# One step of a two-layer diffusion transformer with experts: where the last expert sums are merged, and x scaled before it is turned

## The chip, the cores and the metric

The kernel runs on one core of a Trainium2 chip. The metric is the device time of one execution in microseconds; three runs of the kernel before gave 1192.93 to 1195.01 us, median 1194.34 us. The engines of the core work on their own instruction streams and meet only at semaphores: TensorE (PE, and PEld for its weight loads), VectorE (DVE), ScalarE (ACT), GpSimd (POOL), and SyncE (SP), which here only asks for transfers.

## The reference

384 tokens of width 1024 (128 context tokens, 256 latent ones) go through two layers. Each layer is

```
x = x + g1 * mixer(rms_norm(x, norm1) * (1 + scale1) + shift1)
x = x + g2 * moe  (rms_norm(x, norm2) * (1 + scale2) + shift2)

rms_norm(x, g) = x * rsqrt(mean(x * x) + 1e-6) * g
```

Shift, scale and gate come from a linear map of the condition (context and latent tokens have their own). The mixer is windowed attention beside a convolution module, both from one input projection. The moe picks, for every token, 2 of 16 experts (width 512); an expert is `(silu(h @ w_gate) * (h @ w_up)) @ w_down`, and a token's two results are summed with its weights. After the second layer one more rms_norm, with `final_norm`, gives the outputs `y_prompt` and `y_sample`; the keys and values of the context tokens are outputs too. All of it is float32.

## The kernel before, in words

The tokens are three tiles of 128 (`NT = 3`: tile 0 is context, 1 and 2 are latent). x stays in SBUF as `x_tok`, 128 tokens by 1024 columns for each tile, and is worked on by half rows of 512 columns. The order of each engine's work is written out by hand in one program per engine; every hand-over is a semaphore, and PSUM has eight banks whose uses are counted in a table (`bank_table`).

**A norm.** It stands in four places before a product (`n1` and `n2` in each layer) and once at the end. ScalarE squares each half row of x with a running sum, and a square root gives `rms` (`square_half`, L1369 to L1377). VectorE takes the reciprocal `rstd` and scales a 128x128 identity with it, which gives `diag` (`root_out`, L1893 and L1896). TensorE multiplies four 128x128 blocks of a half row by `diag` (`turn_x`, L802): x comes out scaled and turned, channels on partitions. ScalarE and VectorE each apply shift and scale to one of a tile's two halves (`modulate`, L1387 and L1905) and write `hT` (first norm) or `h2T` (second norm).

**The experts.** Expert weights come in megabyte chunks through two sets of six slots (`ring`, `second`), asked for by SyncE in order as slots come free. The first six experts' rows go to memory and are gathered by GpSimd's indirect transfers. From the seventh on, an expert's rows are laid back onto tokens by TensorE (`back`, L878 and L879): six half rows of sums in banks 0, 1, 4 and 7. VectorE adds expert e's sums, with the token's weight, to `nat` while TensorE is in expert e + 1 (`add_rows`, L1963): tiles 0 and 1 before its product `hid` (L1939: silu of the gate product times the up product), tile 2 after it. `hid` is turned by TensorE (L838), and the down product (L853) follows.

**The last expert, 15.** GpSimd waits until VectorE has added a tile of expert 14, multiplies the tile of `nat` by the gate `g2b` (L1848) and adds it to x (L1850), 128x1024 each, tile by tile. Expert 15's sums are added to x by VectorE without `nat`: one instruction from PSUM times weight times gate into `routed` (L1915), one that adds `routed` to x (L1919), for six half rows (`add_routed`). The root of tile 0 comes after tiles 0 and 1, the others after tile 2. ScalarE squares all six half rows in this order, and only then modulates for the next layer. TensorE fills some of its waits there with products that nobody reads (`stay_busy`, L756). qkv's first product of the next layer (L907) needs tile 0 modulated; the turns of tile 2 stand between qkv's first and second product.

**The last norm.** For tiles 0 and 1 GpSimd multiplies x by the norm's weight `fnormb` (L1854) and ScalarE by `rstd` (L1731); for tile 2 VectorE does both in two half rows (L2437). ScalarE's queue asks for the output transfers (L1734, L1746).

`hT` and `nat` each have one place in SBUF, and other tiles lie over them at other times (`g2b` and `routed` over `hT`, for one).

## Time and profile before

| what | value |
|---|---|
| median of three runs | 1194.34 us |
| the profiled execution | 1193.36 us, of which the span from first to last instruction is 1191.6 us |
| granted TensorE clock, mean | 0.978 of full speed |
| PE busy | 1096.3 us (92%) |
| DVE busy | 639.9 us (54%) |
| ACT busy | 454.3 us (38%) |
| POOL busy | 70.9 us (6%) |
| HBM read and written | 316.54 MB and 8.95 MB |

Busy time counts an engine as busy while an instruction is in it; a busy TensorE is not one at its peak, since its matmuls overlap. A float32 matmul appears as two records. The two layers take turns of the same stages: in the span the first layer ends about 600 us, the second at the end. The chain in the page is followed back from the last instruction: at each step to what released it.

### The profile page before, as it was taken

The page shows a single profiled execution, that of the slowest core. Times are in us where ns is not written, and L with a number is a line of the kernel's source. Part 1 is how long each engine was busy: PE and PEld are TensorE (multiplying, and loading weights), DVE is VectorE, ACT ScalarE, POOL GpSimd, SP SyncE. Part 2 cuts the span into 40 slices and gives each one's busy share as a digit, 9 for nine tenths or more (in the row PEclk, how much of TensorE's full clock was granted, in tenths as well). Part 3 has the DMA queues.
Part 4 walks back from the last instruction along what each step waited for, and adds up shares of the span by engine and source line. Part 5 has one row for each costly group of instructions (what it writes and reads, how often), then busy time and mean ns, then how long its engine had stood idle before and what let it go on. Part 6 is the DMA issues. An engine that isn't in the chain of part 4 may idle for free.

```text
span 1191.6 us, 18071 instructions
## 1 busy us (share of the span) xinstructions
PE 1096.3 (92%) x6379; PEld 756.0 (63%) x6380; DVE 639.9 (54%) x1270; ACT 454.3 (38%) x815; POOL 70.9 (6%) x84
## 2 busy tenths in 40 slices
PE   3999889999998999899989988999999999999993
PEld 1799667768873444555469967775987554445551
DVE  0466899876550002554464779997647000245456
ACT  2434666454431122122254265765333221112224
POOL 2000000000100000100230000000001000000006
PEclk9999999999998999899999998999999999999996
DMA  7833655633598999999943364554117999999971
GB/s 305 293 111 126 246 211 203 219 109 109 206 409 340 391 382 418 416 420 421 389 151 107 124 224 170 212 213 177 38 60 295 355 410 424 419 418 419 422 326 54
DMA packets 84821, 319.94 MB, mean 268 GB/s; under 512 B 9409, under 2 KB 41569, under 8 KB 53452
## 3 DMA queue, kind: packets, MB, share of 16 engines
q1 hardware_dynamic: 77104, 302.25, 65.4%
q10 hardware_dynamic: 4428, 9.30, 2.1%
q0 software_dynamic: 3200, 7.26, 1.6%
q8 instruction: 49, 0.80, 0.3%
q14 instruction: 40, 0.33, 0.1%
HBM read 316.54 MB, written 8.95 MB: 273 GB/s over the span
## 4 chain that ended last, share of the span: by engine, by line
PE 59%; DVE 22%; DMA 10%; issue 6%; ACT 2%; DVEq 1%; POOL 0%; SPq 0%; POOLq 0%; ACTq 0%
PE ps L820 10%; PE ps L853 9%; DVE conv L2088 7%; PE ps L823 6%; PE ps L907 5%; PE ps L959 3%; PE ps L960 3%; PE ps L961 3%; PE ps L1173 3%; DMA back_rows<-expert_rows,row_at 3%; DMA ring<-in_w_in 2%; DMA ring<-in_w_e_up 2%; DMA ring<-in_w_ada 2%; DVE w_lo L2104 2%; PE ps L1081 2%
## 5 line engine op out<-in xcount | busy, mean ns | idle before, releaser
L1939 DVE TENSOR_TENSOR hid<-silu,ps 128x256 f32<-128x256 f32 (+1 forms) x32 | 14.8, 463 | 229.7 <-PE ps L820 117.9
L2088 DVE SCALAR_TENSOR_TENSOR conv<-ub,dw,conv 128x414 f32<-128x414 f32 x240 | 137.1, 644 | 0.1
L961 PE MATMUL ps<-h_hi,w_lo 128*128 128x384 f32 x384 | 130.1, 339 | 0.0
L820 PE MATMUL ps<-second,xgT 128*64 128x256 f32 x896 | 106.5, 386 | 4.1 <-issue 4.0
L820 PEld LDWEIGHTS ps<-second,xgT 128*64 128x64 f32 x896 | 65.8, 138 | 45.8 <-issue 20.8
L959 PE MATMUL ps<-h_hi,gate_hi 128*128 128x384 f32 x256 | 90.4, 353 | 0.3 <-DVE w_lo L2104 0.3
L1963 DVE SCALAR_TENSOR_TENSOR nat<-ps,weight,nat 128x512 f32<-128x512 f32 x96 | 66.2, 745 | 41.8 <-PE ps L879 41.8
L960 PE MATMUL ps<-h_lower,gate_hi 128*128 128x384 f32 x256 | 86.9, 339 | 0.0
L961 PEld LDWEIGHTS ps<-h_hi,w_lo 128*128 128x128 f32 x384 | 73.0, 190 | 0.0
L1405 ACT ACTIVATE hidT<-ps 128x256 f32<-128x256 f32 (+1 forms) x32 | 13.4, 417 | 153.4 <-PE ps L838 153.4
L853 PE MATMUL ps<-ring,hidT 128*64 128x512 f32 (+1 forms) x256 | 70.3, 610 | 1.2 <-issue 0.5
L820 PE MATMUL ps<-ring,xgT 128*64 128x256 f32 x576 | 66.3, 381 | 1.5 <-DMA ring<-in_w_e_gate 1.2
L853 PE MATMUL ps<-second,hidT 128*64 128x512 f32 (+1 forms) x256 | 65.2, 596 | 1.2 <-issue 1.1
L907 PE MATMUL ps<-ring,hT 128*128 128x256 f32 x288 | 62.9, 379 | 0.1
L780 PE MATMUL ps<-ring,condT 128*32 128x512 f32 x384 | 49.9, 634 | 12.4 <-DMA ring<-in_w_ada 12.4
L1947 DVE TENSOR_TENSOR orow_lo<-ps,orow_hi 64x512 fp32r<-64x512 f32 (+1 forms) x40 | 27.6, 689 | 60.2 <-ACT orow_hi L1425 55.1
L820 PEld LDWEIGHTS ps<-ring,xgT 128*64 128x64 f32 x576 | 43.3, 137 | 26.1 <-issue 8.6
L907 PEld LDWEIGHTS ps<-ring,hT 128*128 128x128 f32 x288 | 54.4, 190 | 7.8 <-issue 0.5
L959 PEld LDWEIGHTS ps<-h_hi,gate_hi 128*128 128x128 f32 x256 | 49.2, 192 | 6.1 <-issue 3.6
L853 PEld LDWEIGHTS ps<-ring,hidT 128*64 128x64 f32 (+1 forms) x256 | 24.8, 150 | 39.4 <-issue 37.9
L960 PEld LDWEIGHTS ps<-h_lower,gate_hi 128*128 128x128 f32 x256 | 49.3, 193 | 0.0
L1425 ACT ACTIVATE orow_hi<-ps 64x512 fp32r<-64x512 f32 (+1 forms) x40 | 23.7, 592 | 59.8 <-PE ps L853 59.3
(292 smaller groups left out, 2050.9 us busy)
## 6 DMA issues: line engine op xcount, KB each, us to landing
ring<-in_w_ada SPq DMA_DIRECT2D x48, 1024.0 KB, 7.9
second<-in_w_e_gate SPq DMA_DIRECT2D x32, 1024.0 KB, 11.4
second<-in_w_e_up SPq DMA_DIRECT2D x32, 1024.0 KB, 12.5
ring<-in_w_e_gate SPq DMA_DIRECT2D x32, 1024.0 KB, 15.6
second<-in_w_e_down SPq DMA_DIRECT2D x32, 1024.0 KB, 15.9
ring<-in_w_e_up SPq DMA_DIRECT2D x32, 1024.0 KB, 16.0
ring<-in_w_e_down SPq DMA_DIRECT2D x32, 1024.0 KB, 13.6
ring<-in_w_in SPq DMA_DIRECT2D x30, 1024.0 KB, 9.6
```

The lines of the kernel that those rows point to most:

```text
L780: last = pe.matmul(ps[32 * j:32 * j + 32, b, :], condT[:, k, :], rows[:, j * 512:(j + 1) * 512], start=(k == 0), stop=(k == KD - 1))
L820: last = pe.matmul(ps[64 * hh:64 * hh + 64, b, 0:256], rows[:, k, 0:64], slots[at][:, o:o + 256], start=(k == 0), stop=(k == KD - 1))
L823: last = pe.matmul(ps[:, b, :], rows[:, k, :], slots[at][:, kk * 512:(kk + 1) * 512], start=(k == 0), stop=(k == KD - 1))
L853: last = pe.matmul(out, cols, slots[4 + part][:, o:o + 512], start=(k == 0), stop=(k == KE - 1))
L907: last = pe.matmul(ps[:, b, 0:256], hT[:, k, t * P:(t + 1) * P], ring[slot_of(l, "qkv", c, 0)][:, k * 256:(k + 1) * 256], start=(k == 0), ...
L959: pe.matmul(ps[:, b, 0:T], upper, hi[:, k, 0:T], start=(k == 0), stop=False)
L960: pe.matmul(ps[:, b, 0:T], upper, lower_rhs(k), start=False, stop=False)
L961: last = pe.matmul(ps[:, b, 0:T], lower[:, o:o + P], hi[:, k, 0:T], start=False, stop=(k == k_tiles - 1))
L1173: last = pe.matmul(ps[:, b, 0:HALF], part[:, t, k * P:(k + 1) * P], place[:, t, half_at * HALF:(half_at + 1) * HALF], start=(i == 0), stop ...
L1947: dve.tensor_tensor(orow_lo[a:z, o:o + 512], ps[a:z, 5 + h, :], orow_hi[a:z, o:o + 512].bitcast(F32), ALU.subtract).then_inc(fr[5 + h], 1)
L1963: dve.scalar_tensor_tensor(sums, ps[:, b, :], weight[:, t, bass.ds(at, 1)], sums, ALU.mult, ALU.add).then_inc(fr[b], 1)
L2088: dve.scalar_tensor_tensor(conv[:, i, :], src, w, conv[:, i, :], ALU.mult, ALU.add).then_inc(tapped, 1)
```

## The change

- **Sums.** `nat` now takes expert sums up to expert 13 only. GpSimd merges `nat` into x as soon as a tile of expert 13 is added. VectorE adds expert 14's sums straight to x (`add_late`, two instructions for a half row) during expert 15, in the places where it added them to `nat`; each tile waits for GpSimd's merge of that tile. Expert 15's sums follow them (`add_last`).
- **Order at the end of a layer.** VectorE adds three half rows, takes the root of tile 0, adds two, takes the root of tile 1; then, if a layer follows, modulates tile 0 of that layer, adds the last half row and modulates tile 1. ScalarE modulates tile 0 after it has squared tile 1, ahead of tile 2's squares, and tile 1 after those. The first norm of layer 1 uses other banks (2, 3, 4, 7, 0, 1) so that it does not need those of the last sums.
- **Turn.** `root_out` multiplies the tile's two half rows of x by `rstd` into `normed_x` instead of building `diag`; `turn_x` transposes those blocks with the identity. This holds for all four places before a product.
- **Last norm.** VectorE multiplies all three tiles by `rstd` and `fnormb`, in half rows, tile 0 ahead of tile 2's root, then 2, then 1; GpSimd and ScalarE no longer take part. Tile 0 goes out in one transfer, tiles 2 and 1 in two each.
- **Places.** `hT` and `nat` swap their places from layer to layer, with all that lies over them (`home[l]`), so that layer 1's `hT` can be written while layer 0's gate and `routed` are still read. This is only names in the other lines of the diff, which are left out below.

```diff
-        layers.append(take(PRE_USES + (NEXT_USES if l + 1 < DEPTH else [])))
+        stages = PRE_USES if l == 0 else [("n1", [2, 3, 4, 7, 0, 1])] + PRE_USES[1:]
+        layers.append(take(stages + (NEXT_USES if l + 1 < DEPTH else [])))
...
@@ turn_x (TensorE) @@
-                pe.wait_ge(diag_r, (2 * l + which) * NT + (t + 1))
+                pe.wait_ge(normed_r, (2 * l + which) * (2 * NT) + (i + 1))
                 for k in range(4):
-                    last = pe.matmul(ps[:, b, k * P:(k + 1) * P], x[:, t, (4 * h + k) * P:(4 * h + k + 1) * P], diag[:, t, :],
-                                     start=True, stop=True)
+                    last = pe.transpose(ps[:, b, k * P:(k + 1) * P], normed_x[:, t, (4 * h + k) * P:(4 * h + k + 1) * P], ident[:])
...
@@ ScalarE, end of a layer @@
                 for i in range(2 * NT):
                     act.wait_ge(x_r, l * (4 * NT) + (2 * NT + i + 1))
                     square_half(2 * l + 2, BY_TILE, i)
-                    if l == DEPTH - 1 and i == 3:
-                        y_tile(0)
+                    if l + 1 < DEPTH and i == 3:
+                        act.wait_ge(mod_r, l * 2 + 3)
+                        modulate("n1", 0, 0, l + 1)
+                if l + 1 < DEPTH:
+                    modulate("n1", 0, 1, l + 1)
...
@@ GpSimd @@
                     for b, u in SUM_BANKS[2 * t:2 * t + 2]:
-                        pool.wait_ge(freed[b], expert_use(b, l, NE - 2) + (u + 1))
+                        pool.wait_ge(freed[b], expert_use(b, l, NE - 3) + (u + 1))
...
-            pool.wait_ge(fn_in, 16)
-            for t in range(NT - 1):
-                pool.wait_ge(rms_r, 2 * DEPTH * NT + (t + 1))
-                pool.tensor_tensor(x[:, t, :], x[:, t, :], fnormb[:], ALU.mult).then_inc(y_scaled, 1)
...
@@ VectorE, root_out @@
-                    dve.tensor_scalar(diag[:, t, :], ident[:], rstd[:, t:t + 1], None, ALU.mult).then_inc(diag_r, 1)
+                    for h in range(2):
+                        row = slice(h * 512, (h + 1) * 512)
+                        dve.tensor_scalar(normed_x[:, t, row], x[:, t, row], rstd[:, t:t + 1], None, ALU.mult).then_inc(normed_r, 1)
...
@@ VectorE @@
+            def add_late(tiles):
                 for t in tiles:
+                    dve.wait_ge(x_merged, l * (2 * NT) + 2 * t + 2)
+                    add_routed(full, freed, lambda b: expert_use(b, l, NE - 2), NE - 2, x_late, [(t, 0), (t, 1)])
+
+            def add_last(halves, signal):
+
+                for t, h in halves:
+                    dve.wait_ge(x_late, l * (2 * NT) + (2 * t + h + 1))
+                    add_routed(full, freed, lambda b: expert_use(b, l, NE - 1), NE - 1, signal, [(t, h)])
...
@@ VectorE, one expert; the same again for tile 2 after hidden @@
-                        add_rows(full, freed, lambda b: expert_use(b, l, before_e), before_e, range(0, 2), before_e == GATHERED)
+                        if e == NE - 1:
+                            add_late(range(0, 2))
+                        else:
+                            add_rows(full, freed, lambda b: expert_use(b, l, before_e), before_e, range(0, 2), before_e == GATHERED)
                         hidden(full, freed, lambda b: expert_use(b, l, e), expert_use(4, l, e) - 1, small)
...
@@ VectorE, end of a layer @@
+                def y_rows(t):
+                    dve.wait_ge(fn_in, 16)
+                    for h in range(2):
+                        half_row = slice(h * 512, (h + 1) * 512)
+                        dve.scalar_tensor_tensor(x[:, t, half_row], x[:, t, half_row], rstd[:, t:t + 1], fnormb[:, half_row],
+                                                 ALU.mult, ALU.mult).then_inc(y_r, 1)
...
-                    last_rows(x_r)
+                    last_lo()
+                    add_last([(0, 0), (0, 1), (1, 0)], x_r)
                     root_out(2 * l + 2, 0)
-                    last_tile(x_r)
+                    add_last([(1, 1), (2, 0)], x_r)
+                    root_out(2 * l + 2, 1)
+                    if l + 1 < DEPTH:
+                        modulate("n1", 0, 0, l + 1)
+                        add_last([(2, 1)], x_r)
+                        modulate("n1", 0, 1, l + 1)
+                    else:
+                        add_last([(2, 1)], x_r)
+                        y_rows(0)
...
-                for t in range(1, NT):
-                    root_out(2 * l + 2, t)
+                root_out(2 * l + 2, NT - 1)
+                if l + 1 == DEPTH:
+                    y_rows(2)
+                    y_rows(1)
```

## Rows read from the trace of the kernel before

**Rows 1.** The page's chain that ended last, share of the span by engine.

```profile
PE 59%; DVE 22%; DMA 10%; issue 6%; ACT 2%; DVEq 1%; POOL 0%; SPq 0%; POOLq 0%; ACTq 0%
```

**Rows 2.** The chain in order of time: start us, us, what (records).

```profile
43.02 1.78 PE ps L802 x16
...
107.49 1.31 PE ps L985 x12
...
361.43 3.54 issue
364.97 6.31 PE ps L823 x8
...
371.50 3.44 PE ps L823 x8
```

**Rows 3.** The same chain at the end of layer 0's experts.

```profile
562.43 26.99 DMA ring<-in_w_e_up
...
592.37 0.43 DVE hid L1939
```

**Rows 4.** Stage table, layer 0's experts: busy time by engine, then clock, DMA share, GB/s.

```profile
370.00:380.00 10.00, 10.00 (x33) 3.79 (x32) 0.00 (x0) 1.57 (x3) 0.00 (x0) 0.99 0.75 247
```

**Rows 5.** TensorE's groups: line, names, shapes, count, busy us, mean ns, idle before.

```profile
L802 PE MATMUL ps<-diag,x_tok 128*128 128x128 f32 x192 | 25.3, 288 | 3.0 <-DVE diag L1896 3.0
...
L1132 PE MATMUL ps<-ident,h2T 128*128 128x128 f32 x48 | 7.3, 322 | 0.0
```

**Rows 6.** VectorE's groups of tensor_scalar from SBUF: mean ns is the second number.

```profile
L1925 DVE TENSOR_SCALAR own<-count,rank_at 128x128 f32<-128x128 f32 x60 | 13.5, 283 | 1.9 <-issue 1.3
...
L2299 DVE TENSOR_SCALAR place<-count,posf 128x384 fp32r<-128x384 f32 x12 | 5.0, 415 | 0.3 <-DVE posf L2290 0.3
```

**Rows 7.** Timeline of the layer boundary: start us, us, engine, what, idle before it.

```profile
600.65 0.75 DVE L1915 SCALAR_TENSOR_TENSOR routed<-ps,weight,g2b 128x512 f32<-128x512 f32 x1 [1.06 <-PE ps L879]
...
605.75 0.29 ACT L1377 ACTIVATE rms<-ssq,half_ms 128x1 f32<-128x1 f32 x1
...
612.67 1.36 DVE L1905 TENSOR_SCALAR hT<-ps,coef,mod 128x128 f32<-128x128 f32 x4
...
614.28 3.69 PE L907 MATMUL ps<-ring,hT 128*128 128x256 f32 x16
...
619.60 22.61 PE L907 MATMUL ps<-ring,hT 128*128 128x256 f32 x104
```

**Rows 8.** Timeline of the last layer's expert 15 and end.

```profile
1157.19 0.68 DVE L1925 TENSOR_SCALAR own<-count,rank_at 128x128 f32<-128x128 f32 x3
...
1159.39 2.72 DVE L1963 SCALAR_TENSOR_TENSOR nat<-ps,weight,nat 128x512 f32<-128x512 f32 x4 [1.52 <-PE ps L879]
...
1160.97 2.37 POOL L1848 TENSOR_TENSOR nat<-nat,g2b 128x1024 f32<-128x1024 f32 x1 [86.24 <-DVE nat L1963]
...
1163.43 0.42 DVE L1939 TENSOR_TENSOR hid<-silu,ps 128x256 f32<-128x256 f32 x1 [1.32 <-issue]
...
1171.72 0.75 DVE L1915 SCALAR_TENSOR_TENSOR routed<-ps,weight,g2b 128x512 f32<-128x512 f32 x1 [1.07 <-PE ps L879]
...
1172.93 2.68 POOL L1850 TENSOR_TENSOR x_tok<-x_tok,nat 128x1024 f32<-128x1024 f32 x1
...
1173.32 0.74 DVE L1915 SCALAR_TENSOR_TENSOR routed<-ps,weight,g2b 128x512 f32<-128x512 f32 x1
...
1174.10 2.07 DVE L1919 SCALAR_TENSOR_TENSOR x_tok<-routed,ones,x_tok 128x512 f32<-128x512 f32 x1
...
1186.27 1.41 DVE L2437 SCALAR_TENSOR_TENSOR x_tok<-x_tok,rstd,fnormb 128x512 f32<-128x512 f32 x2
...
1187.60 1.28 ACTq L1746 DMA_DIRECT2D out_y_sample<-x_tok  x2
```

**Rows 9.** Stage table, layer boundary: columns as in rows 4.

```profile
610.00:612.00 2.00, 1.74 (x8) 1.48 (x8) 1.47 (x4) 1.53 (x6) 0.00 (x0) 0.50 0.08 27
```

**Rows 10.** VectorE's timeline in expert 14 of the last layer.

```profile
1145.62 2.73 DVE L1963 SCALAR_TENSOR_TENSOR nat<-ps,weight,nat 128x512 f32<-128x512 f32 x4 [1.51 <-PE ps L879]
```

More of the change, by code:

```diff
@@ L229, in over @@
             return nc.alloc_sbuf_tensor_at(name, shape, dt, offset=start_of[first] + 4 * at)
-        place = over("place", "hT", 0, [P, NT, ROWS])
+        class Homes:
+            pass
+        home = []
+        for l in range(DEPTH):
+            h = Homes()
+            one, other = ("hT_home", "nat_home")[::1 if l % 2 == 0 else -1]
+            h.hT = over(f"hT{l}", one, 0, [P, KD, T], F32)
+            h.nat = over(f"nat{l}", other, 0, [P, NT, D], F32)
+            h.place = over(f"place{l}", one, 0, [P, NT, ROWS])
+            h.g2b = over(f"g2b{l}", one, 0, [P, 2, D], F32)
+            h.routed = over(f"routed{l}", one, 2 * D, [P, 2, 512], F32)
+            h.h_hi = over(f"h_hi{l}", other, 0, [P, KD, T])
+            h.h_lower = over(f"h_lower{l}", one, 0, [P, KD, T])
+            h.merged_hi = over(f"merged_hi{l}", other, 0, [P, KD, T])
+            h.merged_lo = over(f"merged_lo{l}", one, 0, [P, KD, T])
+            h.nat_lo = over(f"nat_lo{l}", other, 0, [P, NT, D])
+            h.xgT_odd = over(f"xgT_odd{l}", other, 0, [P, KD, P], F32)
+            h.out_rows = [over(f"out_rows{b}_{l}", other, (1 + b) * D, [P, D], F32) for b in range(2)]
+            h.back_rows = [over(f"back_rows0_{l}", "qkv", 0, [P, D], F32), over(f"back_rows1_{l}", one, 2 * D, [P, D], F32)]
+            home.append(h)
         h2T = over("h2T", "mix", 512, [P, KD, T], F32)
         g1b = over("g1b", "ub", 0, [P, 2, D], F32)
-        g2b = over("g2b", "hT", 0, [P, 2, D], F32)
         mixed = over("mixed", "probs", 0, [P, 2, 512], F32)
-        routed = over("routed", "hT", 2 * D, [P, 2, 512], F32)
         fnormb = over("fnormb", "ring0", 0, [P, D], F32)
         assert start_of["conv"] >= start_of["ub"] + 2 * D * 4
-        h_hi = over("h_hi", "nat", 0, [P, KD, T])
         h_lo = [over(f"h_lo{q}", first, 0, [P, 4, T]) for q, first in enumerate(("csq", "qT"))]
@@ L274, in build @@
         xgT = over("xgT", "probs", 0, [P, KD, P], F32)
-        xgT_odd = over("xgT_odd", "nat", 0, [P, KD, P], F32)
-        out_rows = [over(f"out_rows{b}", "nat", (1 + b) * D, [P, D], F32) for b in range(2)]
-        back_rows = [over("back_rows0", "qkv", 0, [P, D], F32), over("back_rows1", "hT", 2 * D, [P, D], F32)]
         count768 = late_over("count768", [P, ROWS])[:]
@@ L318, in build @@
         st = sb("st", [P, 2, 8])
-        diag = sb("diag", [P, NT, P])
         ssq = sb("ssq", [P, 2 * NT])
@@ L906, in qkv_product @@
                     for k in range(KD):
-                        last = pe.matmul(ps[:, b, 0:256], hT[:, k, t * P:(t + 1) * P],
+                        last = pe.matmul(ps[:, b, 0:256], home[l].hT[:, k, t * P:(t + 1) * P],
                                          ring[slot_of(l, "qkv", c, 0)][:, k * 256:(k + 1) * 256], start=(k == 0), stop=(k == KD - 1))
@@ L1223, in row_expert @@
                 def row_expert(e, before_e, in_second, turn, before_turn):
-                    gate, up, _, _, _ = row_parts(e, in_second, turn, xgT if in_second else xgT_odd)
+                    gate, up, _, _, _ = row_parts(e, in_second, turn, xgT if in_second else home[l].xgT_odd)
                     _, _, _, turn_hid, down = row_parts(before_e, not in_second, before_turn, None)
@@ L1384, in modulate @@
                 c = min(t, 1)
-                dst = hT if which == 0 else h2T
+                dst = home[l].hT if which == 0 else h2T
                 for k in range(4):
@@ L1439, in _ @@
                 act.wait_ge(mod_r, l * 2 + 1)
-                for t in range(NT):
+                for t in range(NT) if l == 0 else (NT - 1,):
                     modulate("n1", 0, t, l)
@@ L1738, in _ @@
                     square_half(2 * l + 2, BY_TILE, i)
-                    if l == DEPTH - 1 and i == 3:
-                        y_tile(0)
-            y_tile(1)
-            for h in range(2):
-                act.wait_ge(y_r, h + 1)
-                act.dma_start(A["y_sample"][0, P:2 * P, h * 512:(h + 1) * 512], x[:, NT - 1, h * 512:(h + 1) * 512]).then_inc(y_out, 16)
-            act.wait_ge(y_out, 64)
+                    if l + 1 < DEPTH and i == 3:
[3 more added lines that the diff above has]
+                    modulate("n1", 0, 1, l + 1)
+            act.wait_ge(y_r, 2)
+            act.dma_start(A["y_prompt"][0], x[:, 0, :]).then_inc(y_out, 16)
+            for i, t in enumerate((2, 1)):
+                for h in range(2):
+                    act.wait_ge(y_r, 2 * i + (h + 3))
+                    act.dma_start(A["y_sample"][0, (t - 1) * P:t * P, h * 512:(h + 1) * 512], x[:, t, h * 512:(h + 1) * 512]
+                                  ).then_inc(y_out, 16)
+            act.wait_ge(y_out, 80)
             act.wait_ge(par_in, 32 * DEPTH)
@@ L1902, in modulate @@
                 c = min(t, 1)
-                dst = hT if which == 0 else h2T
+                dst = home[l].hT if which == 0 else h2T
                 for k in range(4):
@@ L2011, in _ @@
                     coefficients(0, 0)
-                for t in range(NT):
+                for t in range(NT) if l == 0 else (NT - 1,):
                     modulate("n1", 0, t, l)
```

126 lines of the change are left out of this document (56 added, 70 removed).

## The prediction

> **What bounds the kernel now.** I read the page's chain by engine first: TensorE holds 59% of what ended last, VectorE 22% [rows 1]. Then the chain in order of time, to see where the four norms and the ends of the two expert loops lie on it. All of them do. The turns of x stand on it as 1.78 us for two (16 matmul records) with TensorE on both sides [rows 2]; the same 1.78 us stands there five times, at 43, 304, 311, 879 and 887 us. At the end of each layer the chain leaves TensorE: expert 15's products wait in VectorE's `hid`, and then everything is VectorE's: add a half row, take the root, scale, turn. Third, the weights: the load that ends layer 0's expert loop is issued at 562.43, when a slot comes free, and lands 26.99 us later, `hid` of expert 15 following at 592.37 [rows 3]. But that stream had a gap at 370 to 380 us (DMA share 0.75) [rows 4], so what TensorE gains ahead of the gap moves the stream too.
>
> The terms below are worked out on the profiled execution: span 1191.6 us, 1193.36 us with what lies around it, 0.98 us under the median of the runs, 1194.34 us. I apply the difference to the median.
>
> **Turns (gain).** Four matmuls by `diag` are 8 records (192 in 24 turns); a transpose is one record (48 for 48) at about the same length [rows 5], and 12 of them stand on the chain with 1.31 us, 0.109 each [rows 2]. So two turns cost 0.87 instead of 1.78: 0.91 less. Tiles 0 and 1 of layer 0's first norm lie beside the w_ada loads and give nothing; tile 2 lies between qkv products: 0.9. In each second norm two pairs of turns are packed between out products and logits: 1.8; the third pair would then wait for the root of tile 2, which itself comes 0.9 earlier. I take 0.9 + 1.85 + 1.85 = 4.6. Layer 0's 2.75 must pass the weight stream; it does if the gap stays, else down to 0.
>
> **Scaling before the turn (cost).** Each root is followed by two VectorE scalings of 128x512 instead of one of 128x128. From SBUF a tensor_scalar takes 283 ns at 128 columns and 415 at 384 [rows 6], 0.52 ns a column, so 0.48 at 512 and about 0.9 us for a pair, 0.65 more than `diag`. In the second norms this lies beside out products; at the layer boundary it is in the sum below.
>
> **Layer boundary, from the first add of expert 15 (T).** T is 600.65 now; qkv's first product starts at T+13.6 and its second at T+18.95 [rows 7]. After: a half is two instructions, 1.46 us a pair when nothing stalls. Now one `x_tok` add, at 602.89, takes 2.07 instead of 0.75 with GpSimd's add running beside it. The last layer's row of the same kind, at 1174.10, ends 0.56 after GpSimd's own end [rows 8]. With GpSimd done, three halves take until T+4.4; the root of tile 0 is there at T+4.1 (square to root is 1.08 after the add, [rows 7]); root and scaling end at T+5.5 and its turns at T+6.1. Two more halves, root, scaling of tile 1: T+9.4. VectorE's modulation of tile 0 (1.36, [rows 7]) ends at T+10.7, ScalarE's at T+9.5, since it now goes before the squares of tile 2. qkv starts at T+10.8, ends at T+14.4. The last half, tile 1's modulation, root and scaling of tile 2 end at T+14.5; its two turns at T+15.4: gain 3.5. Queued behind the new modulations are the squares of tile 2 on ScalarE and the last half on VectorE; both are inside these times. The new banks were last read by silu and `hid`, long before.
>
> The clock takes some back. TensorE has turns until T+6.1, nothing until T+9.1, then 0.9 us of work. Now, after 2.7 us without work, the granted clock fell to 0.50 (1.2 GHz) [rows 9], and it was up again for qkv (16 records in 3.69). After, the low stretch falls on qkv's first product: 0 to 1.85 us, I take 1.1. Net gain 2.4.
>
> **Expert 15's adds (cost, both layers).** This is the step that speaks against the change. VectorE's order is: own rows, expert 14's adds of tiles 0 and 1, `hid`, tile 2. Four adds were 2.72 us and ended 1.3 before `hid`, which TensorE's up product released [rows 8]. Now they are eight instructions, 5.84 us. Queued behind them is `hid`, behind that TensorE's turn of `hid`, down, and all that follows.
>
> In layer 1 without any collision `hid` starts at 1159.39 + 5.84 = 1165.23: 1.8 late. But GpSimd now starts 1.58 after expert 13's adds, as it does after expert 14's today (1160.97 against 1159.39), so at 1145.62 + 1.58 = 1147.20, and its six operations, 11.96 us from first to last start, run until 1161.5 [rows 8, 10]. The first `x_tok` add (1160.18) meets the last one and ends at 1162.1: `hid` at 1166.4, 3.0 late. Expert 15's own rows (1157.19) run against GpSimd's fifth operation. No row shows such a tensor_scalar against GpSimd: if it is not held, 3.0 stands; if it is held to 1159.1 and gets through between two operations, 3.5; if GpSimd's last operation goes ahead of its second instruction, 4.7. I take 3.5, the middle, with 1.8 and 4.7 as ends.
>
> On the stall, the rows show the add whose inputs are both in SBUF held (2.07); `routed`, from PSUM, took its usual 0.74 in the middle of the same GpSimd add [rows 8]. The Trainium skill (SBUF — State Buffer, "Who interferes with whom") says that a VectorE instruction contends with GpSimd if it has two SBUF inputs or runs in a two-port mode, tensor_scalar among these, and that the loser waits for the whole instruction. The first half agrees with 2.07 against 0.75; the second half no row here shows. By it the cost would be 3.5 or 4.7, without it 3.0.
>
> In layer 0, where the same rows stand at 572.20 (expert 13's adds) and 588.01 (expert 14's), GpSimd would be done about when the late adds start (572.20 + 1.58 + 14.3 = 588.1), so 588.01 + 5.84 puts `hid` 1.5 late, with own rows held 2.4; I take 1.9.
>
> TensorE then stands idle before the turn of `hid` for some 2 us in layer 0 and 3.6 in layer 1. After an idle stretch that ended with 3.54 us of issue, 8 products of 512 columns took 6.31 us instead of 3.44 [rows 2]. For layer 1 I take 1.7 (0 to 3.4), for layer 0 nothing (0 to 1.7). Tile 2's late adds (2.9 us) fit under the down product (3.65).
>
> **Last layer's end, from its first add (T = 1171.72).** Now three adds take 2.07 instead of 0.75, each beside a GpSimd operation, and the last output DMA goes out in the pair at 1187.60, which takes 1.28 [rows 8]: the second about T+16.5, and the span ends 3.4 later. After: six halves at 1.46 with two roots between end at T+9.2; tile 0's two scalings lie beside tile 2's squares; the root of tile 2 at T+10.5; four scalings by root and `fnormb` (two took 1.41, [rows 8], 0.66 from start to start) end at T+13.5, the last DMA goes out at once: 3.0 earlier. GpSimd's scalings vanish. `fnormb` was asked for at 1156.89 and does not hold it.
>
> **Sum.** Gains 4.6 + 3.5 + 3.0 = 11.1. Costs 1.9 + 3.5 for the late `hid`, 1.1 + 1.7 for the clock = 8.2. Net 2.9 us faster: 1190.5 for the profiled execution, 1191.4 us against the median. Ends: costs at 1.5 + 1.8 alone, 1186.5; costs at 2.4 + 4.7 + 1.85 + 3.4 + 1.7 and layer 0's 2.75 lost, 1194.34 - 8.35 + 14.05 = 1200.0.
>
> **Rivals.**
> - The late `hid` costs only its instructions: GpSimd's operations and VectorE's fall into each other's gaps and the clock holds. Costs 1.5 + 1.8 + 1.1: 1187.6. For it: VectorE's instructions from PSUM run unharmed beside GpSimd. Against: GpSimd has under 0.1 us between its operations. 0.2.
> - Layer 0's early gain is eaten by the weight stream, which is full at the end: 2.75 lost, 1194.2, no change. For it: the 26.99 us load. Against: the gap at 370 to 380, behind which the stream follows TensorE. 0.28, with other small losses of that kind.
> - Slower: the wait in expert 15 lets the clock fall under the down products of both layers. Place: after `hid`; price 1.7 in layer 0 and 3.4 in layer 1, with own rows losing to GpSimd (2.4 and 4.7) and qkv's first product wholly slow (1.85). 14.05 of costs against 11.1: 1197.3. It decides once TensorE's idle before `hid` is long enough in layer 1 for a stretch like 361 to 365. Against: in layer 0 the idle is short. 0.17.
> - The change does not do what it says, transposes costing as much as the matmuls: 4.6 lost, 1196.0. The 48 single records speak against it. 0.03.
>
> My forecast has 0.32, and with the first rival the faster side 0.5. The measurement tells 0.2%, 2.4 us, from no change: faster 0.5, same 0.3 (the second rival and the forecast's weak edge), slower 0.2. The likeliest case's own range is 1189.5 to 1192.5; the 8-in-10 range is 1186.5 to 1197.3, to both outer rivals.
>
> **What would show it.** Right: 8 records a pair of turns; `x_tok` adds of 0.75 in the last rows; qkv's first product about T+11 and the second before T+17; last DMA issue about T+13.5. `hid` of expert 15 some 2 us after up in layer 0 and 3.5 in layer 1, with one add or own row held by GpSimd there, is the step I trust least. The prediction is wrong if `hid` is on time, or if layer 0's loop ends no earlier than before.

## The result, and the profile after

The changed kernel took 1203.2 us (median of six runs, 1198.44 to 1208.58) against 1193.31 us (1192.4 to 1195.01) beside it: ratio 1.0089, 95% interval [1.0059, 1.0118]. The forecast was 1191.4 us and its range ended at 1197.3. The profiled execution took 1198.44 us, span 1196.7 us, the lowest of the six. The times of the six go with the mean granted clock of TensorE: 0.973 in this one, 0.964 and 0.966 in the two of 1208.6 us. The shifts below are those of the profiled executions, where 5.1 us of span were lost.

First the page's chain that ended last, by engine; it answers to [rows 1].

```profile
PE 48%; DVE 24%; issue 15%; DMA 9%; ACT 2%; DVEq 1%; POOL 0%; SPq 0%; POOLq 0%; ACTq 0%
```

"Issue", time in which an engine waited for nothing that the profile shows, went from 6% to 15%. Two places explain much of what follows. One is the second norm. The chain of the changed kernel there (start us, us, what; [rows 2] has the same kinds of row):

```profile
302.29 0.87 PE ps L814 x8
...
313.70 6.98 PE ps L1118 x32
320.68 4.16 PE ps L1143 x24
```

Stage tables of layer 0's and layer 1's second norm (us, PE busy (records), granted clock, DMA share, GB/s), the kernel before:

```profile
313.00:323.50 10.50, 10.50 (x99) 1.00 0.98 406
885.00:905.00 20.00, 19.20 (x141) 0.91 0.81 329
```

and the changed kernel:

```profile
313.00:323.50 10.50, 9.89 (x47) 0.52 0.86 339
885.00:905.00 20.00, 18.29 (x99) 0.74 1.02 425
```

A pair of turns is 0.87 us instead of 1.78, as forecast. But the granted clock is at 0.50 (1.2 GHz) from 313.4 to 323.6 and from 886.8 to 897.1. The last 32 products of the logits take 6.98 us instead of 3.50, which is this row of the kernel before:

```profile
316.89 3.50 PE ps L1107 x32
```

What TensorE did before the clock fell: out products, transposes, 16-column products (the logits of the first tile), 0.83 us of nothing, two more transposed turns, and again 0.61 us of nothing, in which it fell.

The second place is a stall of TensorE in layer 1's experts, 4.52 us in the middle of 16 products:

```profile
951.93 1.07 PE ps L831 x7
953.00 4.52 issue
957.53 2.29 PE ps L831 x9
```

The kernel before stood 2.07 us there:

```profile
957.98 2.07 issue
```

Third, expert 15 of the last layer, as a timeline (start us, us, engine, what, idle before it), against [rows 8]:

```profile
1158.81 2.35 POOL L1856 TENSOR_TENSOR nat<-nat,g2b 128x1024 f32<-128x1024 f32 x1
...
1159.41 4.34 DVE L1942 TENSOR_SCALAR own<-count,rank_at 128x128 f32<-128x128 f32 x3
...
1161.25 2.42 POOL L1858 TENSOR_TENSOR x_tok<-x_tok,nat 128x1024 f32<-128x1024 f32 x1
...
1163.78 0.75 DVE L1920 SCALAR_TENSOR_TENSOR routed<-ps,weight,g2b 128x512 f32<-128x512 f32 x1
...
1169.03 0.52 PE L842 MATMUL ps<-ident,own 128*128 128x128 f32 x3 [3.49 <-DVE routed L1920]
1169.59 0.41 DVE L1956 TENSOR_TENSOR hid<-silu,ps 128x256 f32<-128x256 f32 x1
```

Own rows, three small instructions, took 4.34 us beside GpSimd instead of 0.68. The late adds, which are expert 14's sums added by `add_late`, took 5.81, and `hid` came 4.1 us after the up product's end (1165.5); in the kernel before it came 0.1 after. In layer 0 it is the same picture, but the adds begin only 0.2 us later than expert 14's products would have let them, and `hid` is 1.8 after the up product's end:

```profile
580.51 4.24 DVE L1942 TENSOR_SCALAR own<-count,rank_at 128x128 f32<-128x128 f32 x3
584.78 0.75 DVE L1920 SCALAR_TENSOR_TENSOR routed<-ps,weight,g2b 128x512 f32<-128x512 f32 x1
...
590.59 0.41 DVE L1956 TENSOR_TENSOR hid<-silu,ps 128x256 f32<-128x256 f32 x1
```

The layer boundary (T = 600.01) answers to [rows 7], the last layer's end (T = 1179.77) to the end of [rows 8]:

```profile
600.01 0.75 DVE L1920 SCALAR_TENSOR_TENSOR routed<-ps,weight,g2b 128x512 f32<-128x512 f32 x1 [1.07 <-PE ps L890]
...
605.57 2.12 PE L768 MATMUL ps<-ones_b 128*128 128x512 bf16 x6
...
607.52 1.04 PE L814 MATMUL ps<-ident,mix 128*128 128x128 f32 x8
...
610.98 3.72 PE L918 MATMUL ps<-ring,hT 128*128 128x256 f32 x16 [0.83 <-DVE hT L1911]
...
615.41 0.81 PE L918 MATMUL ps<-ring,hT 128*128 128x256 f32 x3
```

```profile
1179.77 0.75 DVE L1920 SCALAR_TENSOR_TENSOR routed<-ps,weight,g2b 128x512 f32<-128x512 f32 x1 [1.12 <-PE ps L890]
...
1190.38 2.74 DVE L2422 SCALAR_TENSOR_TENSOR x_tok<-x_tok,rstd,fnormb 128x512 f32<-128x512 f32 x4
1191.16 2.46 ACTq L1753 DMA_DIRECT2D out_y_sample<-x_tok  x4
```

qkv's first two products start at T+11.0 and T+15.4, and the span ends at T+16.9 instead of T+19.9.

To see where time went in every kernel of the experiments below, I matched the same TensorE instruction in two traces and took the difference of its starts. In us against the kernel before (minus is earlier); the first column is the time in the kernel before:

```
  us   place                   after  turns_alone sums14  pad96  mm_n2 psum_first
 300   layer 0, out products   -2.00    -0.65     -0.17    0.92  -1.65   -1.82
 312   before the last logits  -3.81    -2.46     -1.98   -0.89  -1.65   -1.82
 323   after the turns of h2    1.80     3.33      3.81    4.90  -1.58   -1.75
 586   expert 15, layer 0      -3.41    -1.38     -0.42    1.36  -1.90   -3.19
 620   qkv, layer 1            -4.18     1.62     -1.72    1.62  -1.57   -4.78
 888   in the second norm      -6.52    -0.72     -1.82   -0.28  -1.55   -4.91
 950   layer 1, experts        -2.70     3.21      2.49    3.33  -1.40   -3.63
 970   after the stall          0.40     5.84      5.45   -0.72  -5.31   -7.70
1140   expert 14                0.65    11.73      5.66   -0.53  -4.74   -7.43
1150   up to expert 15          2.22    11.72      5.66    0.93  -3.38   -5.98
1172   after hid                8.04    12.19      6.76    6.25   4.01   -2.56
 end   of the span              5.1     12.9       5.3     3.3    1.1    -5.5
```

### The profile page after: what moved, and what is told of

It is laid out like the page before. It is cut to its first block, busy times and chain, and to the rows that moved or that the text cites. A ratio compares the mean times of both kernels' runs of the same rounds, so it can differ in the third digit from the quotient of the medians.

```text
span 1196.7 us, 17910 instructions
## 1 busy us (share of the span) xinstructions
PE 1092.7 (91%) x6283; PEld 747.7 (62%) x6284; DVE 659.7 (55%) x1298; ACT 452.6 (38%) x813; POOL 65.2 (5%) x82
## 4 chain that ended last, share of the span: by engine, by line
PE 48%; DVE 24%; issue 15%; DMA 9%; ACT 2%; DVEq 1%; POOL 0%; SPq 0%; POOLq 0%; ACTq 0%
DVE conv L2105 7%; PE ps L831 7%; PE ps L864 6%; PE ps L918 5%; PE ps L834 3%; PE ps L970 3%; PE ps L1184 3%; PE ps L971 3%; PE ps L972 3%; DMA back_rows<-expert_rows,row_at 3%; DMA ring<-in_w_in 2%; DVE w_lo L2121 2%; DMA second<-in_w_e_gate 2%; DMA ring<-in_w_ada 2%; PE ps L1092 2%
## 5 line engine op out<-in xcount | busy, mean ns | idle before, releaser
L831 PEld LDWEIGHTS ps<-second,xgT 128*64 128x64 f32 x896 | 64.8, 138 | 47.6 <-issue 19.9
L1980 DVE SCALAR_TENSOR_TENSOR nat<-ps,weight,nat 128x512 f32<-128x512 f32 x84 | 57.9, 745 | 33.6 <-PE ps L890 33.6
## 6 DMA issues: line engine op xcount, KB each, us to landing
ring<-in_w_e_gate SPq DMA_DIRECT2D x32, 1024.0 KB, 14.3
```

What stands on the lines that cost most here:

```text
L831: last = pe.matmul(ps[64 * hh:64 * hh + 64, b, 0:256], rows[:, k, 0:64], slots[at][:, o:o + 256], start=(k == 0), stop=(k == KD - 1))
L1980: dve.scalar_tensor_tensor(sums, ps[:, b, :], weight[:, t, bass.ds(at, 1)], sums, ALU.mult, ALU.add).then_inc(fr[b], 1)
```

## The experiments

My theory after the first look: behind transposes the granted clock falls, behind the matmul turns it did not, and this with the late `hid` is the loss. The stall at 953 I first took for chance.

**mm_n2: matmul turns in the second norm only.** In `turn_x` of the changed kernel:

```diff
-                    last = pe.transpose(ps[:, b, k * P:(k + 1) * P], normed_x[...], ident[:])
+                    block = normed_x[...]
+                    if which == 1:
+                        last = pe.matmul(ps[:, b, k * P:(k + 1) * P], block, ident[:], start=True, stop=True)
+                    else:
+                        last = pe.transpose(ps[:, b, k * P:(k + 1) * P], block, ident[:])
```

> Only the turns of the second norm are matmuls by the identity again; the scaled x, the first norms' transposes, the boundary's order and expert 15's late adds stay. Theory (the transposes let the granted clock fall): no stretch at 0.50 from the logits to the turns of h2 (now 10.2 us in each layer), 32 logits products in about 3.5 us instead of 6.98 and 6.74, a pair of turns 1.78 us instead of 0.87. TensorE stands there -2.0 us against the kernel before in layer 0 (now +1.8) and -4.7 in layer 1 (now -2.7): 5.8 us less in all, 1197.4 us, ratio to before 1.003. Rival (the low stretch comes from the 0.83 us gap ahead of it or by chance, not from the form of the turns): it stays, and the longer turns make it 3.6 us slower than the changed kernel: 1206.8, ratio 1.011.

Measured: 1195.06 us, ratio 1.0004 [0.999, 1.0017], 9.0 us better than the changed kernel beside it (`after_again`, 1204.05); the theory had said 5.8. The stage table of this kernel, same columns as above:

```profile
313.00:323.50 10.50, 10.50 (x96) 1.00 1.01 424
885.00:905.00 20.00, 19.15 (x141) 0.91 0.90 346
```

Full clock in layer 0, and in layer 1 the 3.4 us that the kernel before has too. The rival is not settled by this, though: the longer turns also fill the 0.83 and 0.61 us of nothing (TensorE is never idle for 0.1 us from 300 to 329). The extra gain stands in another place: at 950 to 970 us, where this kernel has no stall at all (table: -1.40 to -5.31).

**turns_alone: the kernel before with the new turn and nothing else** (`diag` out; `normed_x`, two scalings a tile and `pe.transpose` in, as in the change).

> The kernel before with the turns alone changed: x scaled by VectorE in two instructions a tile, then transposed; order, sums and last norm as before. Theory (clock): 0.9 us gained in the first norm of layer 0, then the clock at 0.50 for about 10 us from the logits on in each layer, which takes 3.7 us net in layer 0 and 2.0 in layer 1 (where the kernel before has a short low stretch of its own): about 5 us slower, 1198.3, ratio 1.004. The step as predicted: 4.6 us faster, 1188.7, ratio 0.996.

Measured: 1208.03 us, ratio 1.0115 [1.0098, 1.0133]. The step that I had priced as 4.6 us of gain costs 13 us by itself; the sign is the theory's, the size is not. The table shows the second norms (+5.8 and about +4), 3.0 at the layer boundary, and two stalls: 3.87 us at 959 and one of 4.03 at 1095 with low clock behind it (5.84 at 970 to 11.72 at 1140). This second one, 5.9 of the 13 us, is VectorE's: TensorE waits for `orow_lo`, before which VectorE stood 4.19 us in issue, with an 8 KB instruction load at 1091.1. No other profile has it, those of the changed kernel included. At the boundary the scalings lie on VectorE's path, and the chain shows qkv's first product at low clock, against 3.69 us in [rows 7]:

```profile
614.21 6.29 PE ps L906 x16
```

**sums14: sums up to expert 14 by VectorE again,** merged after that; the order at the boundary and the last norm stay as changed.

```diff
-                        if e == NE - 1:
-                            add_late(range(0, 2))
-                        else:
-                            add_rows(..., range(0, 2), ...)
+                        add_rows(..., range(0, 2), ...)
@@ the same for tile 2; GpSimd @@
-                        pool.wait_ge(freed[b], expert_use(b, l, NE - 3) + (u + 1))
+                        pool.wait_ge(freed[b], expert_use(b, l, NE - 2) + (u + 1))
@@ add_last @@
-                    dve.wait_ge(x_late, l * (2 * NT) + (2 * t + h + 1))
+                    dve.wait_ge(x_merged, l * (2 * NT) + 2 * t + 2)
```

> The changed kernel with the sums again taken by VectorE up to expert 14 and merged by GpSimd only then, so that no routed sums of expert 14 lie ahead of hid of expert 15 and GpSimd does not run beside its own rows. Theory (the late hid cost about 2.8 us in layer 0 and 4 to 4.9 in layer 1, own rows 4.3 us instead of 0.68): own rows 0.68, hid within 1 us of the up product; back come stalls of 1.3 us an x_tok add beside GpSimd, one at the boundary and two or three in the last rows (T+16.9 to T+18 or 19 at the end). Net 3 to 5 us less than the changed kernel: 1199, ratio 1.005. Rival (the late hid is hidden, the loss is the clock in the second norm and in layer 1's expert loop alone): the stalls come back and nothing else, 1205 to 1207, ratio 1.011.

Measured: 1199.33 us, ratio 1.0039 [1.0022, 1.0056]; the theory. Own rows took their 0.68 us, and `hid` came 0.1 after the up product. From 1140 us to the end of the span it gained 0.4 us (5.66 to 5.3) where the changed kernel lost 4.4 (0.65 to 5.1), so the stalls of the adds to `x_tok` did not eat this. Of the difference, 1.5 us is what every kernel with late adds loses between 1140 and 1150. There the chain of the changed kernel shows VectorE without work to do and without an instruction:

```profile
1139.58 4.25 issue
1143.83 0.32 DVEq L539
```

Within that stall an 8 KB instruction load starts (1141.89). All nine profiles with late adds lose 1.3 to 1.6 us here, the three others of a new kernel, without them, nothing.

**after_again: the changed kernel once more.**

> The changed kernel once more, unaltered, for a second profile: which of its losses stand in every execution? Theory: the 0.50 stretch from the logits to the turns of h2 in both layers and the late hid of expert 15 (own rows 4.2 to 4.4) stand again, at the same size; the 3.5 to 5 us lost within layer 1's expert loop (a TensorE gap of 4.52 us at 953, then 0.50 until 961.8) do not stand in the same place or size, as no step of the change is there. Rival: that gap is the change's too and stands again within 0.5 us.

Measured: 1204.05 us, ratio 1.008 [1.0063, 1.0098]. The low stretch in both second norms and the late `hid` stood again. So did the stall, 3.60 us at 956.0. Here my theory fell; the rival held as to the place, but not as to the size, which moved by 0.9 us where the rival allowed 0.5. In the first profile of the changed kernel one 16 KB instruction load starts within the stall, at 955.3, and TensorE goes on at 957.5. The DMA view of 953 to 957.5 (queue, kind: packets, MB, share) has it:

```profile
q8 instruction: 1, 0.02, 1.3%
```

So the next theory: the stall depends on where TensorE's code lies, and the change, with fewer instructions, moved the code.

**pad96: the changed kernel with 96 more TensorE instructions at its start.**

```diff
+            for _ in range(24):
+                pe.matmul(ps[:, 6, 0:16], crow[:, :], ident[0:16, 0:16], start=True, stop=True)
             pe.wait_ge(freed[7], FIRST + 1)
```

> The changed kernel with 24 small matmuls more (96 instructions of TensorE, 16 columns each, result unused) at its very start, where TensorE waits for w_ada anyway: no step of the change is touched, but TensorE's code lies 96 instructions later, as in the kernel with matmul turns in the second norm. Theory (the 3.6 to 4.5 us gap of TensorE at 953 to 960 us, ended by a 16 KB instruction load, depends on where the code lies): the gap is gone or under 1.5 us and layer 1's loop ends 5 to 8 us earlier against the unaltered changed kernel, 1196 to 1199, ratio 1.001 to 1.004, the low clock from the logits on staying in both layers. Rival (the gap follows from the timing of layer 1's second norm): it stays at 3.5 to 4.5 us, 1203 to 1204, ratio 1.008.

Measured: 1201.36 us, ratio 1.0056 [1.0042, 1.0069]. The stall is gone; the chain runs through:

```profile
957.93 1.95 PE ps L833 x16
959.88 0.37 PE ps L851 x2
960.25 1.88 PE ps L833 x16
```

It gained less than expected because the 48 small records took 10.4 us at the start and put it 3.0 us behind the changed kernel at 60 us (+1.07 against -1.94). From 950 to 970 it is 4.0 us earlier where the changed kernel is 3.1 later. The second norms stay low (0.69 and 0.74 in the two stretches): the low clock behind the transposes stays when the code lies elsewhere. With this, the stall goes with one number in all 13 profiles, those of the runs below included: with 6283 TensorE matmul records (changed kernel twice, turns_alone, sums14) it is 3.6 to 4.5 us, with 6331 (mm_n2, mm_n2_sums14, psum_first twice, stay_n2 and this one) there is none, with 6379 (before, mm_all, h2_mm) 2.1 to 2.8. The profile's pages have the same split in the count of 16 KB instruction loads (queue, kind: count, MB, share). It is 49 for the changed kernel and in all seven profiles with the stall, 48 for this kernel and in all six without:

```profile
q8 instruction: 49, 0.80, 0.3%
```

```profile
q8 instruction: 48, 0.79, 0.3%
```

In the seven, one such load begins between 0.4 us ahead of the stall and 2.3 us into it, and TensorE goes on 2.2 to 2.5 us after the load began. So the stall is long where its load begins late.

**mm_n2_sums14: both repairs.**

> Both repairs in one: matmul turns in the second norm, sums up to expert 14 by VectorE and merged after that. Theory (the two costs are separate and add): the 8.5 us that the matmul turns gave and what the late hid still costs there, 3.3 us in layer 0 and 8.75 in layer 1 (from -4.74 to +4.01 against the kernel before) less about 1.4 and 2.4 that stay: 1187 to 1190, ratio 0.993 to 0.996. Rival (stalls of the x_tok adds beside GpSimd, and the clock after the last wait, eat it): 1193 to 1196, ratio 0.999 to 1.001.

Measured: 1191.72 us, ratio 0.9974 [0.9961, 0.9988], between what the two expect. The profiled execution, 1187.41 us, was its fastest, and there expert 15 and the end of layer 1 cost 1.9 us (from -7.87 at 1140 to -6.0 at the end, against the kernel before), as much as the theory allows them. The other executions were 4 us slower on median, and no trace shows where.

**psum_first: of the late sums only the products ahead of `hid`,** on top of mm_n2.

```diff
-                            add_late(range(0, 2))
+                            late_routed(range(0, 2))   # nat = sums * weight * gate, four instructions
                         hidden(...)
-                            add_late(range(2, NT))
+                            late_x(range(0, 2))        # x += nat
+                            late_routed(range(2, NT))
+                            late_x(range(2, NT))
```

> Matmul turns in the second norm and the late sums as in the change, but ahead of hid of expert 15 stand only the four routed products of tiles 0 and 1, written into the dead sums, and their four adds to x come behind hid. It parts the eight instructions (5.84 us) from own rows held by GpSimd (4.3 us). Theory (both cost): hid 2.4 to 3 us earlier than with eight instructions, still 1.5 to 2.5 late because of own rows, and no or a shorter low clock behind it in layer 1: 3 to 6 us less than with the matmul turns alone, ratio 0.995 to 0.998. Rival (own rows alone set hid, VectorE's adds fit): hid within 0.5 us of where it was, ratio 1.000.

Measured: 1188.46 us, ratio 0.9944 [0.9926, 0.9962], the best. In the timeline of layer 1 own rows are held just as long, and yet `hid` follows 0.1 us after the up product:

```profile
1151.21 4.37 DVE L1961 TENSOR_SCALAR own<-count,rank_at 128x128 f32<-128x128 f32 x3
...
1155.45 3.67 PE L835 MATMUL ps<-ring,xgT 128*64 128x256 f32 x32
1155.61 2.73 DVE L1938 SCALAR_TENSOR_TENSOR nat<-ps,weight,g2b 128x512 f32<-128x512 f32 x4
1159.23 0.42 DVE L1975 TENSOR_TENSOR hid<-silu,ps 128x256 f32<-128x256 f32 x1 [0.89 <-issue]
```

So with own rows held, four or eight instructions decide. Expert 14's adds begin 2.2 us after own rows in [rows 8] and 4.4 after them here; four instructions leave room for these 2.2 us, eight do not. The 1.5 us that I expected to stay did not: in all four profiles with four instructions `hid` is 0.1 us behind the up product in layer 0 and 0.1 to 0.9 in layer 1, in the five with eight it is 1.8 and 2.1 to 4.1.

**mm_all: matmul turns in the first norms too** (`if True` in the edit of mm_n2).

> All turns as matmuls by the identity, in the first norms too. By the prediction's step for turns it costs 0.9 us in layer 0's first norm and at the boundary 0.9 on each of three pairs, of which one or two stand on the path: 1.8 to 2.7 us slower than with matmuls in the second norm alone, ratio 1.002. Rival (the transposes cost the clock at the boundary as well: 0.50 there for 3.4 to 6.9 us): qkv's first two products at full clock and 1 to 2 us given back, ratio 0.999 to 1.000.

Measured: 1200.39 us, ratio 1.0043 [1.0028, 1.0059], slower than either expected. The boundary itself gains 2.5 us (VectorE 2.8 late at T, both qkv products 0.3 late), at qkv's second product half a microsecond to one less than with transposes, so the price in the first norms is about the step's. What I had left out is the code's place: with 6379 records the stall is back (2.71 us at 958.3, low clock behind it until 965.1), and the clock fell in layer 0's second norm too, from 320.0 to 326.8, in spite of matmul turns.

**stay_n2: psum_first with transposes again, and four wide bf16 products ahead of each turn of the second norm.**

```diff
+                if which == 1:
+                    stay_busy(b, 4)
                 pe.wait_ge(normed_r, (2 * l + which) * (2 * NT) + (i + 1))
```

> The kernel with the four routed products ahead of hid, its second norm's turns as transposes once more, with four wide bf16 matmuls of ones (512 columns, result overwritten by the turn) ahead of each turn of the second norm; TensorE's instructions are as many as with matmul turns, so its code lies in the same place. Theory (transposes do not hold the granted clock, other matmuls beside them do): no 10 us at 0.50 from the logits on, at most the 3.4 to 6.8 us that the kernel with matmul turns has in layer 1; a pair of turns and its eight matmuls takes 0.87 + 8 x 0.23 = 2.7 us instead of 1.78, two pairs a layer on the path: 3 to 4 us slower than with matmul turns, ratio 0.997 to 0.998. Rival (transposes in the stretch themselves bring the clock down): 10 us at 0.50 in both layers again, 32 logits products in 6.7 to 7 us, 11 us slower in all, ratio 1.003 or more.

Measured: 1195.36 us, ratio 0.9999 [0.9984, 1.0013], between the two. Its stage table in layer 0:

```profile
303.00:321.00 18.00, 18.00 (x115) 1.00 0.46 177
321.00:328.00 7.00, 7.00 (x36) 0.51 0.90 343
```

The clock holds through all six turns, and falls after them, within the logits and the 24 transposes of h2; in layer 1 it is low from 901.5 to 904.9 only. So with the wide products it held, and transposes beside them did not bring it down. The wide products also fill the time in which TensorE was idle, so this run does not part the two either.

**psum_first_again.**

> The kernel with matmul turns in the second norm and the four routed products ahead of hid once more, unaltered, in more rounds: it stood at 0.9944 [0.9926, 0.9962] with four executions. Theory (it beats both kernels): ratio 0.993 to 0.997, every execution under the median of the kernel before. Rival (a lucky draw of where the low clock falls): 0.997 to 0.999, as with VectorE's sums up to expert 14, which had the same span in its profile (1185.6 against 1186.1) and the median 1191.7.

Measured: 1190.49 us (1187.96 to 1194.23, 11 executions), ratio 0.996 [0.9947, 0.9972]. It beats both kernels; all executions lie under the other's median of 1195.41.

**h2_mm: psum_first with the transposes of h2 as matmuls too** (the same replacement in `h2n`).

> The kernel with matmul turns in the second norm and the four routed products ahead of hid, and now the 24 transposes of h2 after the logits as matmuls by the identity too, so that the second norm has no transpose left. Theory (a run of transposes and 16-column products lets the granted clock fall, the same data as matmuls does not): no stretch at 0.50 between 300 and 330 us nor between 870 and 905, where the kernel with transposes of h2 alone has 3.4 to 6.8 us in layer 1. Rival (the logits' 16 columns are to blame): 3.4 us or more stay in layer 1. The time says less: up to 2.7 us more on TensorE in layer 0, nothing in layer 1, where VectorE's routing is longer, and TensorE's code lies 96 instructions later in layer 1, as in the kernel with all turns as matmuls, by which the gap at 958 us would come back (2.7 us and a low stretch, 6 us in all): ratio 0.996 to 1.003.

Measured: 1198.47 us, ratio 1.0027 [1.0008, 1.0045]. The stage table, same columns:

```profile
313.00:323.50 10.50, 10.50 (x79) 0.81 0.99 401
885.00:905.00 20.00, 20.00 (x155) 1.00 0.70 278
```

Layer 1 is clean, as the theory said. Layer 0 is not: low from 319.4 to 326.2, without one transpose and with TensorE at work all the while. So neither transposes nor idle time are needed for the clock to fall; the 16-column products before it are left as the suspect, and were not tried alone. The stall came back, as in the other two profiles with 6379 records:

```profile
960.03 1.01 PE ps L835 x8
961.04 2.77 issue
963.81 1.31 PE ps L835 x8
```

## Why the prediction was wrong, step by step

**Turns: the step that failed.** It reads "I take 0.9 + 1.85 + 1.85 = 4.6". The lengths were right: the table has 1.8 us between 300 and 312 in every kernel with transposes. But the step priced only the instructions that it replaced, and took the clock of those behind them as given: it put the low clock in the second norms at nothing, without a reason. Five profiles with transposes in the second norm (changed kernel twice, turns_alone, sums14, pad96) have 0.50 for 10.2 to 13.7 us in both layers; with matmul turns it is nothing in five profiles of layer 0 and 6.8 us in two, and in layer 1 0 to 6.8. In the changed kernel that took 5.6 us in layer 0 (-3.81 to +1.80) and 3.8 in layer 1 (-6.52 to -2.70). The rival in which transposes gain nothing had 0.03 and the reason "costing as much"; none had them cost. Neither of the two signs of being wrong that the prediction named came: `hid` was late, and layer 0's expert 15 began 3.4 us earlier. What brings the clock down is not parted: the five profiles also have 0.83 us of idle time ahead of the third pair of turns, which the shorter turns leave in both layers, and no profile with matmul turns or wide products has it.

The Trainium skill (TensorE: Matmul & The Clock Gate, "Part 4: PE-mode transpose") says that the full clock does not engage for transpose mode. The five profiles agree in that the clock fell behind such turns; the turns of stay_n2 at full clock (1.00 from 303 to 321 us) and h2_mm's 6.8 us without a transpose show that it isn't the whole reason.

**The weight stream** was half right, the other way round. I asked whether it would eat a gain; mm_n2 brings 1.6 us into layer 0's experts and keeps it (-1.58 to -1.90). What arrives late makes up for it: 3.5 to 5.2 us in the five profiles with transposes (four of them in the table, 323 to 586). This is why the low clock in layer 0 hardly reaches the end. About 2 us of it, in the four profiles with 6283 records, is not the weights but a shorter stall at 361 (next step); that the weight stream gives the rest is argued, not shown.

**The code's place was in no term.** I read the 3.54 us of issue at 361 [rows 2] as an idle stretch that costs clock, and never asked what the issue was. Layer 1 has its like at 958, 2.07 us in the kernel before. 96 records fewer (a transpose is one record where such a matmul is two, and 96 weight loads went as well) made it 4.52; from 950 to 970 the changed kernel lost 3.1 us, while the kernels with 6331 records gained 3.6 to 4.1. At 361 in layer 0 it was the other way round: TensorE stands there 2.4 to 2.8 us in the profiles with 6283 records and 4.2 to 4.8 in all others.

**Late `hid`: right, a little low in layer 1.** Forecast 1.9 and 3.5 (ends 1.8 to 4.7); measured 1.8 and 4.1 behind the up product. Own rows were held by GpSimd, the first over the rest of one operation and the third over the whole next (4.34 us in all), which is later than the middle that I took; the adds to `x_tok` then met no GpSimd and took 0.75 each. With the clock behind it (down product 4.5 us instead of 3.65, forecast 1.7 for layer 1) expert 15 lost 5.8 us in layer 1, against 5.2 forecast, and 2.8 in layer 0 against 1.9. The Trainium skill (SBUF — State Buffer, "Who interferes with whom") has tensor_scalar among the instructions that can contend with GpSimd, where the one that comes second waits for the whole of the other. No row of before showed that half of its rule; 4.34 and 4.24 us against 0.68 now agree with it. What I missed are the 1.5 us at 1140 to 1150; that VectorE's longer code brings them is argued from the instruction load in that stall, not shown.

**Boundary: right in its sum, wrong in its clock term.** qkv at T+11.0 and T+15.4 (forecast 10.8 and 15.4). The low clock that I charged to qkv's first product (1.1) came earlier, 600.1 to 606.9, after TensorE had waited 3.46 us for VectorE's `orow_lo` (2.32 in the kernel before); it made the six filling products 2.12 us long, so that the first turn waited for TensorE's queue until T+7.5, and qkv ran at full clock (3.72).

**Last layer's end: right.** Scalings done at T+13.35 (forecast 13.5), 3.0 us gained.

**The slower rival** had the sign, but with 1197.3 only 3.0 us of the 9.9 between the medians, and put them under the down products. Those took their share (0.85 us in layer 1); the greater part stood where the sum had its surest gain.

By the medians: psum_first, which keeps all but the transposes in the second norm and the order of the late adds, stands at 0.996, 4.8 us faster. Eight instructions ahead of `hid` instead of four: 1.0004 against 0.996, 5.2 us. Transposes at the same code place: pad96 against mm_n2, 0.0052 or 6.2 us, less the 3.0 of its start, 3.2. The code's place: the changed kernel against pad96, 0.0024 or 2.9 us, and those 3.0, 5.9. From psum_first to the changed kernel these are 14.3 us, so that it ends 9.5 slower than the kernel before. This chain of ratios closes by construction; only the split is measured, and each of its terms is uncertain by some 2 us.

Left open: why the executions of the changed kernel spread over 10 us while their profile is the fastest (the mean clock goes with it, but only two executions of it have a trace, each the fastest of its six); whether transposed turns, the idle time that they leave or the 16-column products bring the clock down; what sets the time at which the instruction load of the stall begins; and whether the kernel before alone would gain from a shift of its code, which wasn't tried.

## What to carry to other kernels

Price a replaced TensorE instruction together with the clock of what runs behind it: look for the places where transposes, narrow products and short waits follow each other after the edit, and for what wide work would still stand between. When an edit changes the number of instructions ahead of a loop or a branch, read the "issue" stalls of the chain before and after, and move the code by filling instructions before the edit is judged, as pad96 does. On a queue that a product waits in, put what frees it ahead and the rest behind: four instructions there instead of eight were worth 5 us here.

## What the runs showed of the hardware

- Five profiles with transposed turns fell to 1.2 GHz for 10.2 to 13.7 us in each second norm, with TensorE at work for 9.89 of 10.50 us in the changed kernel's layer 0; with four wide bf16 products ahead of each turn (1.04 us for four) it stayed at 2.4 GHz through the turns.
- A stall of 2.1 to 4.5 us in the middle of a run of products came and went with the count of TensorE's records (6283, 6331, 6379), in 13 profiles of 11 kernels without exception; pad96 changed nothing but that count and, with it, 3.0 us at the start. The instruction loads in the span are of 16,384 bytes on one queue and 8,192 on another. In the seven profiles with the stall one of 16,384 begins there, and TensorE goes on 2.2 to 2.5 us after it began. The Trainium skill (Runtime: NRT & Kernel Launch, "Instruction fetch mechanics") says that an engine's instructions come in 16 KiB blocks of 256, fetched ahead of their use, and that a taken branch to a block that is not there waits for it. The 16,384 agree, the 8,192 of the other queue do not; that a branch starts this stall no run here shows, since it stands among products.
- GpSimd held three small tensor_scalar instructions of VectorE (0.68 us together) for 4.2 to 4.4 us in all nine profiles with late adds, and never the adds from PSUM beside it (0.74 to 0.75).
